# A transformer block pair: the row of c and the scan's constants loaded behind the opening modulation's units, two early units in packed pieces

**Profiler page.** How to read it: one execution, slowest core, us unless ns; L and a number is a source line. 1 busy time by engine, 2 the same in 40 slices (tenths; PEclk the granted TensorE clock), 3 DMA queues, 4 the chain that set the end, 5 groups by cost and what they waited for, 6 DMA issues and landing times.

```text
span 2339.6 us, 48669 instructions
## 1 busy us (share of the span) xinstructions
PE 2269.1 (97%) x18378; PEld 2182.1 (93%) x18378; DVE 1648.1 (70%) x2555; ACT 985.2 (42%) x1370; POOL 8.4 (0%) x18
## 2 busy tenths in 40 slices
PE   4899999999999999989999999999999999999999
PEld 3678888999999999989999999999999999999999
DVE  3465565899986666888887888875556766676764
ACT  3322222455444343445444444444445444444442
POOL 0000000000000000000000000000000000000000
PEclk7999999999999999999999999999999999999999
DMA  9956455433446667994555554555556444444443
GB/s 383 419 210 236 187 205 214 173 126 143 143 177 254 238 251 267 338 362 162 182 186 188 188 189 179 179 195 188 188 184 213 156 164 147 154 150 159 146 176 130
DMA packets 69511, 475.62 MB, mean 203 GB/s; under 512 B 7728, under 2 KB 9776, under 8 KB 18384
## 3 DMA queue, kind: packets, MB, share of 16 engines
q1 hardware_dynamic: 68688, 467.59, 54.6%
q0 software_dynamic: 768, 7.26, 0.8%
HBM read 469.58 MB, written 5.24 MB: 203 GB/s over the span
## 4 chain that ended last, share of the span: by engine, by line
PE 82%; DVE 9%; issue 2%; ACT 1%; DVEq 1%; ACTq 0%
PE acc L764 78%; PE aux L764 3%; DVE lo L1125 3%; DVE ar L1342 1%; DVE qla L1335 1%; DVE sc L1314 1%; DVE tt L1340 0%; DVE qlb L1335 0%; DVE raw L1135 0%; PE aux L1020 0%; DVE yab L1141 0%; ACT hi L460 0%; DVE yab L1142 0%; DVE hxu L1142 0%; ACT n L635 0%
## 5 line engine op out<-in xcount | busy, mean ns | idle before, releaser
L1125 DVE TENSOR_TENSOR lo<-raw,hi 128x1024 fp32r<-128x1024 f32 (+1 forms) x716 | 812.3, 1168 | 194.7 <-ACT hi L460 190.9
L460 ACT ACTIVATE hi<-raw 128x1024 fp32r<-128x1024 f32 (+1 forms) x716 | 695.7, 1012 | 313.8 <-PE acc L764 256.4
L764 PE MATMUL acc<-hx,hi 128*128 128x256 f32 (+1 forms) x3072 | 661.0, 312 | 4.3 <-DVE lo L1125 3.8
L764 PEld LDWEIGHTS acc<-hx,hi 128*128 128x128 f32 x3072 | 495.0, 188 | 40.8 <-issue 6.9
L764 PE MATMUL acc<-hxu,hi 128*128 128x256 f32 x2816 | 502.7, 282 | 7.5 <-DVE hxu L1142 7.4
L764 PE MATMUL acc<-hx,lo 128*128 128x256 f32 (+1 forms) x1536 | 473.4, 308 | 0.0
L764 PEld LDWEIGHTS acc<-hxu,hi 128*128 128x128 f32 x2816 | 432.4, 189 | 8.8 <-issue 7.5
L764 PE MATMUL acc<-hxu,lo 128*128 128x256 f32 x1408 | 394.6, 280 | 0.0
L764 PE MATMUL acc<-u,hi 128*128 128x272 f32 (+1 forms) x2048 | 382.3, 287 | 0.0
L764 PEld LDWEIGHTS acc<-u,hi 128*128 128x128 f32 x2048 | 317.3, 188 | 4.5 <-issue 2.5
L764 PEld LDWEIGHTS acc<-hx,lo 128*128 128x128 f32 x1536 | 288.8, 188 | 17.5
(11 more groups left out here) (293 smaller groups left out, 2292.9 us busy)
## 6 DMA issues: line engine op xcount, KB each, us to landing
raw<-wts SPq DMA_DIRECT2D x390, 1024.0 KB, 4.9
raw<-wdown SPq DMA_DIRECT2D x64, 704.0 KB, 4.1
xc<-xct SPq DMA_DIRECT2D x1, 4096.0 KB, 12.6
rawx<-wts SPq DMA_DIRECT2D x2, 1024.0 KB, 28.9
x<-xct SPq DMA_DIRECT2D x1, 2048.0 KB, 10.0
park<-x POOLq DMA_DIRECT2D x1, 2048.0 KB, 10.8
xf<-park POOLq DMA_DIRECT2D x1, 2048.0 KB, 9.3
outt<-outs SPq DMA_DIRECT2D x16, 128.0 KB, 3.7
```

What stands on the lines that cost most here:

```text
L460: A.activation(HI[:, slot, a:b, 0:P], RAW[:, p % 4, a:b, :], ACT.Copy).then_inc(hi_half, 1)
L764: return pe.matmul(*a, **k)
L1125: V.tensor_tensor(LO[:, slot, a:b, 0:P], RAW[:, p % 4, a:b, :], HI[:, slot, a:b, 0:P].bitcast(F32), ALU.subtract).then_inc(lo_half, 1)
```

**Old kernel.**

- time, median of 3 runs (lowest to highest): 2340.42 us (2338.88 to 2342.0)
- the profiled execution's own time; its span: 2341.36 us; 2339.6 us
- PE busy: 2269.1 us (97%)
- VectorE busy: 1648.1 us (70%)
- ScalarE busy: 985.2 us (42%)
- HBM read: 469.58 MB, 203 GB/s over the span
- chain that ended last: PE 82%, DVE 9%, issue 2%
- DMA rate 60 to 100 us; 118 to 140 us: 420 GB/s; 208 GB/s
- granted TensorE clock 28 to 60 us; 60 to 100 us; 100 to 118 us: 0.63; 0.91; 1.00

**Computes.**

```python
silu_c, silu_cc = silu(c), silu(c_ctx)
mod   = silu_c  @ w_mod + b_mod              # 2048 -> 6 * 2048: sh1, sc1, g1, sh2, sc2, g2
mod_c = silu_cc @ w_mod[:, :2 * 2048] + b_mod[:2 * 2048]
hc = rms_norm(ctx, norm1_g) * (1 + mod_c[1]) + mod_c[0]
hx = rms_norm(x, norm1_g) * (1 + sc1) + sh1
z_rec = h @ w_in[:, :4096]                   # for hc and hx: q, zf, zb, v of 8 heads
f = lb + (1 - lb) * sigmoid(z)               # both directions, then a chunked scan
...                                          # token mixer, gated FFN, a second attention block
```

**Modification.** SyncE issues the load of CROW between the units 4 and 1 of head 0, and CON1 behind the unit 3, rather than both ahead of the early units. RAWX is laid out with its 128-column rows side by side (it was cut to the row pitch of 136 columns), so that each partition's 8 KB are one piece. The sigmoid of the row (ScalarE) and the product silu(c) (VectorE) move from the opening into the first recurrent head: the sigmoid behind the high part of the unit 4, the product behind its low part. TensorE waits for CON1 ahead of the first head. VectorE's second half of each early low part waits for the first.

```diff
-        RAWX = at("rawx", 49, [P, 2, 16, PW])
+        RAWX = at("rawx", 49.5, [P, 2, 17, P])
@@ SyncE
-            sp.dma_start(CROW[:], crow.broadcast_to([P, D])).then_inc(in_crow, 16)
-            sp.dma_start(CON1[:], con1).then_inc(in_con, 16)
             for s in range(2):
-                sp.dma_start(RAWX[:, s, :, 0:P], wts[UNIT0["rec"] + 2 * s]).then_inc(raw_early[s], 16)
+                sp.dma_start(RAWX[:, s, 0:16, :], wts[UNIT0["rec"] + 2 * s]).then_inc(raw_early[s], 16)
             with sp.Fori(1, ITERS["mod1"]) as i:
                 for p in range(4):
                     load("mod1", i, p)
             for p, done_by in ((4, 28), (1, 29), (6, 30), (3, 31)):
                 sp.wait_ge(mm_half, 2 * (done_by + 1))
                 fetch("rec", 0, p)
+                if p == 4:
+                    sp.dma_start(CROW[:], crow.broadcast_to([P, D])).then_inc(in_crow, 16)
+            sp.dma_start(CON1[:], con1).then_inc(in_con, 16)
@@ ScalarE
             rows(0)
-            act.wait_ge(in_crow, 16)
-            A.activation(CGATE[:], CROW[:], ACT.Sigmoid).then_inc(crow_sig, 1)
             tables(LOGEXP)
...
                 if peeled:
                     hi("rec", i, 4)
+                    act.wait_ge(in_crow, 16)
+                    act.wait_ge(sq1_read, 4)
+                    A.activation(CGATE[:], CROW[:], ACT.Sigmoid).then_inc(crow_sig, 1)
@@ TensorE
+            pe.wait_ge(in_con, 16)
             rec_head(0, True)
@@ VectorE
             inputs(0)
-            dve.wait_ge(crow_sig, 1)
-            V.tensor_tensor(CROW[:], CROW[:], CGATE[:], ALU.mult).then_inc(crow_set, 1)
-            dve.wait_ge(crow_set, 1)
...
                         dve.wait_ge(hi_half, 2 * (i - 1) + h + 1)
+                        if h:
+                            dve.wait_ge(lo_half, 2 * i - 1)
...
                 if peeled:
                     lo("rec", i, 4)
+                    dve.wait_ge(crow_sig, 1)
+                    V.tensor_tensor(CROW[:], CROW[:], CGATE[:], ALU.mult).then_inc(crow_set, 1)
+                    dve.wait_ge(crow_set, 1)
                 m(0)
```

More of the change, by code:

```diff
@@ L517, in _ @@
                     for a, b in ((0, 8), (8, 16)):
-                        A.activation(HI[:, i - 1, a:b, 0:P], RAWX[:, i - 1, a:b, 0:P], ACT.Copy).then_inc(hi_half, 1)
+                        A.activation(HI[:, i - 1, a:b, 0:P], RAWX[:, i - 1, a:b, :], ACT.Copy).then_inc(hi_half, 1)
             act.sem_inc(raw_full[0], 16)
@@ L1216, in _ @@
                         dve.wait_ge(hi_half, 2 * (i - 1) + h + 1)
-                        V.tensor_tensor(LO[:, i - 1, a:b, 0:P], RAWX[:, i - 1, a:b, 0:P], HI[:, i - 1, a:b, 0:P].bitcast(F32),
+                        if h:
+                            dve.wait_ge(lo_half, 2 * i - 1)
+                        V.tensor_tensor(LO[:, i - 1, a:b, 0:P], RAWX[:, i - 1, a:b, :], HI[:, i - 1, a:b, 0:P].bitcast(F32),
                                         ALU.subtract).then_inc(lo_half, 1)
```

**Effect.** Change in run time: -0.25%.

| | before | after |
|---|---|---|
| time, median of 13 runs each (lowest to highest) | 2341.66 us (2338.88 to 2343.53) | 2334.56 us (2333.71 to 2340.63) |
| the profiled execution's own time; its span | 2341.36; 2339.6 us | 2333.71; 2331.9 us |
| bytes and packets of the DMA queues | 475.62 MB, 69511 | 475.62 MB, 69511 |

The medians differ by 7.1 us. The ratio, estimated over all runs, is 0.9975, with a 95% interval from 0.9968 to 0.9983, which is 5.9 us of 2341.66 us, and between 4.0 and 7.5 us. The median of before is that of 13 runs here, 1.2 us above that of the three runs shown ahead. Bytes and packets are the same to the last one, so the gain is one of when and how fast they move.

The account below looks back on a forecast made before the run. Transfers near 420 GB/s were taken to set the pace until the last opening unit, TensorE from there. From 2340.4 us, minus 8.5 (3.9, 2.5 and 2.1), plus 2.7 given back: 2334.6 us, range 2331.5 to 2338.2.

Parts of the forecast that it names:

- The opening ends 8.5 us earlier: Up to the last opening unit's product at 109.41 us: three things leaving that stretch or going faster save 8.5 us together.
- Packing the two early units is worth 2.1 us: Opening, 25 to 35 us: packed, the early units load at 420 GB/s or so; 2.1 us, called the weakest term.
- The copy of the finished row is worth 2.5 us: Amid the opening loads: the 1.05 MB copy to park now runs after the opening, saving 2.5 us.
- The loads of the row and the constants are worth 3.9 us: Opening: the row of c and the constants, 1.64 MB, leave the stretch, saving 3.9 us at 0.42 MB per us.
- The sigmoid and the product give back 2.7 us, all of it on VectorE's chain to unit 6: First recurrent head: 0.4 us of the sigmoid and all the product, 2.7 us, add to TensorE's 1.43 us wait.
- The constants land before the early products end: End of the opening: the constants, last in the batch, should land in time as the park copy's bytes ahead go.
- The strongest way to slower: First head: row or constants land late, it stands still some 10 us, about 2342 us; slower overall had 0.04.

**Why the prediction was right, and the one step that failed.**

The main cause of the measured saving (7.1 us between the medians, 2341.66 to 2334.56; 5.9 us by the ratio of 0.9975): the opening is bound by a full DMA queue, and 2.7 MB of transfers left it while 2 MB more went at full rate. In the profiled executions the last opening unit starts 8.71 us earlier (109.41 to 100.70 us), and 2.81 of that are given back in the first recurrent head, so that 5.90 us are left at its unit 6.

- *The opening ends 8.5 us earlier.* Right: 8.71 us.
- *Packing the two early units is worth 2.1 us*, read from two slices at 351 and 310 GB/s. Right: done alone it moved the last opening unit by 2.21 us and lifted the slices to 419 and 424 GB/s. The Trainium skill, "DMA: Bandwidth & Descriptors", Specifications, puts the smallest transfer for full rate at 512 B. Here the row pieces of 128 float32 are just that, 512 B on the on-chip side with gaps between them, and they cost 2.2 us for 2 MB against whole 8 KB pieces; the measurement decides.
- *The copy of the finished row is worth 2.5 us.* Right in kind, uncertain in size. With the copy held back on top of the packing it was 1.90 us; with a copy of that size put back into the changed kernel 3.45 us; held back alone it was -0.73 us, in an execution with TensorE's clock at 0.50 up to 65 us and low again from 80 us. Each time the difference from 2.5 us comes with slices of 316 to 382 GB/s behind stretches at the lower clock, in which TensorE was busy without a pause; the clock was not set by any experiment, so that it makes up the difference is argued and not shown. The medians speak for a cost each time, in sizes as uneven: 1.7 us saved with the copy held back alone, 3.6 us more saved with it held back on top of the packing than by the packing alone (5.2 against 1.6), and 5.6 us of the saving lost with one put back.
- *The loads of the row and the constants are worth 3.9 us.* Not run by itself. By subtraction it is 8.71 - 4.11 = 4.60 us (4.11 us is what packing and copy gave together), with the differences of the clock in it. Together with the copy it is firmer: from the kernel with the packing alone to the changed kernel the last opening unit moves by 6.50 us (107.20 to 100.70), at the same mean rate of 414 GB/s from 35 us on in both, and the prediction had 3.9 + 2.5 = 6.4 us.
- *The sigmoid and the product give back 2.7 us, all of it on VectorE's chain to unit 6.* Right in the traces: 2.81 us. Leaving both out brought the distance from the last opening unit to unit 6 from 29.49 to 26.69 us, and the kernel before has 26.68. Of the sigmoid only 0.32 us show as a wait of VectorE (0.4 was predicted). TensorE's wait ahead of unit 6 grew only from 1.43 to 2.19 us, as part of the delay was spent earlier, waiting for the constants; with the constants issued earlier it was 4.23 us, 2.80 more than before. In the median time, leaving both out saved only 1.0 us; why not more is open.
- *The constants land before the early products end.* This is the step that failed. I reasoned that the bytes ahead of them shrink, and left out that the products of the two early units end 8.7 us earlier too, while the bytes between the last opening unit and the end of the constants grow by the row and the constants themselves. Four units, row and constants are 5.83 MB, 13.9 us at 0.42 MB per us, and TensorE had products for 11.9 us only, from 100.70 to 112.63 us. Issued at 102.22 us, behind four units and the row, the constants took 12.8 us to land, and TensorE waited 2.38 us, to 115.01 us. It cost nothing: with the constants issued earlier the wait vanished, and the distance to unit 6 stayed at 29.49 us, since VectorE's chain ends later than TensorE either way. The strongest way to slower was this same wait at 10 us; it came at a quarter of that and off the path.

What the terms do not hold: the medians differ by 7.1 us, the products of unit 6 by 5.9, which is also what the ratio gives. In the pair of profiled executions 1.5 us lie near 1560 us, where the clock of before went to 0.61 for 4 us and that of after stayed at 1.00. Whether such a stretch stands behind the medians' surplus too is open; the interval, 4.0 to 7.5 us, holds both. That the predicted time and the median agree to 0.1 us is luck: the median of the 13 runs of before lies 1.2 us above that of the three from which the sum started, and the predicted saving was 5.8 us and not 7.1.

**What to carry to other kernels.**

Where a stage is bound by a full DMA queue, price everything in it by bytes over the rate, small side loads and stores of other queues too, and look which of them could run where the rate row shows a gap. Against that set the work that loses its hiding place: find the engine whose chain is waited for at the new place, and add the moved work only as far as it lies on that chain. Then check the last load of the moved batch against the new, earlier end of the stage and not the old one: add up the bytes between the two and set them against the work that the waiting engine has meanwhile.

**What the runs showed of the hardware.**

- Loads of 1 MB whose on-chip rows are 512 B pieces with a gap between them cost about 1.1 us more each than packed ones (2.21 us for two), at the same number of packets (69511 in both kernels' pages).
- In this stage, bound by transfers, TensorE could become the slower one for some us while its clock was at 0.50 (1.2 GHz, against 2.4 GHz at 1.00). Three variants show TensorE busy for 5.00 of 5.00 us at 0.50 or 0.58, its buffers freed late, and rates of 316 to 382 GB/s behind it. The low clock alone did not do it: with the packing alone it was at 0.50 from 60 to 65 us too, TensorE was busy for 4.67 us, and the rate stayed at 424 GB/s. The Trainium skill, "TensorE: Matmul & The Clock Gate", Part 1, says that the clock follows how busy TensorE has been recently. That agrees with the opening, where it waits for data, is at 0.50 and comes back to 1.00 as its work gets denser, but at other times in each execution: it is at 1.00 from 55 us on with the change, and for the rest of the opening only from 85 us on with the copy alone held back. Two placements of one 1 MB copy measured 1.90 and 3.45 us, each with another such pattern.
- The wait just ahead of a product can cost by the clock behind it: with TensorE idle for 4.23 us ahead of unit 6 the clock was 0.59 in the next 3.4 us, with 2.19 us idle it was 1.00. The idle time by itself does not decide: around the first head's start 2.38 us idle went with a clock of 0.80 from 112 to 118 us, and 2.92 us idle in another variant with 1.00. These are single executions, not a rule.
